# Token numbers of four expert blocks found on chip, note scatters split around the gathers, weight loads held for the first rows

## The diff under test

Two more blocks (the third and fourth) get their token numbers on chip, into a tile `found`. GpSimd issues four notes, the third block's gather, four notes, the fourth block's gather and the other eight notes. The low part that GpSimd made in routing is made by VectorE. SyncE's loads of the second expert's weights and all behind them wait until the rows of the first two blocks have landed. The comparison tiles move from `gl` and `act_` to `xa[0]`.

```diff
@@ SyncE
             sp.wait_ge(planned, 1)
+            for s in range(2):
+                sp.wait_ge(gathered[s], 16)
             n = trips(sp)
...
@@ VectorE
+            def find_next(b):
+                step(dve.tensor_scalar(shifted[:, :, :], posf[:, :, :], -float(b * P), None, ALU.add))
+                dve.wait_ge(ids_ready, b)
+                find(b, shifted)
+
             find(0, posf)
-            step(dve.tensor_scalar(posf1[:, :, :], posf[:, :, :], -float(P), None, ALU.add))
...
-            dve.wait_ge(ids_ready, 1)
-            find(1, posf1)
+            find_next(1)
...
+            low_in_route(IN_ROUTE[0])
             low_in_route(IN_ROUTE[1])
             x_lo(0, 0)
-            for p in IN_ROUTE[2:]:
-                low_in_route(p)
+            low_in_route(IN_ROUTE[2])
+            find_next(2)
+            low_in_route(IN_ROUTE[3])
+            number_tokens(2)
             x_lo(1, 1)
+            find_next(3)
+            number_tokens(3)
             for tile in xa:
                 dve.memset(tile[:, :], 0.0).then_inc(cleared, 1)
...
@@ GpSimd
-            p = IN_ROUTE[0]
-            pool.wait_ge(ring.w_high, p + 1)
-            pool.tensor_tensor(ring.wl[p % RING][:, :, :], ring.raw[p][:, :, :], ring.wh[p % RING][:, :, :].bitcast(F32),
-                               ALU.subtract).then_inc(ring.w_low, 1)
...
-            for s in range(2):
-                pool.wait_ge(cleared, 2)
-                pool.wait_ge(ids_ready, s + 1)
-                pool.indirect_dma_start(xg[s][:, :], None, h2d[:, :],
-                                        bass.IndirectOffsetOnAxis(ap=ids_x[s][:, 0:1], axis=0), **rows).then_inc(gathered[s], 16)
+            pool.wait_ge(cleared, 2)
+            gather_found(0)
+            gather_found(1)
             pool.wait_ge(consts, CONSTS)
             pool.wait_ge(emptied, 16)
             pool.wait_ge(d, marks["entry"])
-            for q in range(2):
-                for t in range(NT):
-                    pool.indirect_dma_start(slots[:, :], bass.IndirectOffsetOnAxis(ap=pos[:, q, t:t + 1], axis=0),
-                                            entry[:, q, t, :], None).then_inc(placed, 16)
+            note(0, range(0, 4))
+            pool.wait_ge(x_turned, 1)
+            gather_found(2)
+            note(0, range(4, NT))
+            pool.wait_ge(x_turned, 2)
+            gather_found(3)
+            note(1, range(NT))
             pool.wait_ge(placed, 16 * 2 * NT)
-            for s in range(2):
-                pool.wait_ge(gathered[s], 16)
-                load_ids(ids_x[s], s + 2, ids_x_loaded[s])
             load_ids(ids_o[0], 0, ids_o_loaded[0])
-            for s in range(2):
-                pool.wait_ge(x_turned, s + 1)
-                gather(s, 16)
+            load_ids(ids_x[0], 4, ids_x_loaded[0])
             pool.wait_ge(cleared, 4)
             fetch(0, 16)
...
@@ TensorE
+            def between(j):
+                if j == 1:
+                    turn_x(1, 1, 16)
+                    sum_ids(2)
...
             turn_x(0, 0, 16)
-            up(0, 0, FIRST, FIRST, lambda: turn_x(1, 1, 16))
+            up(0, 0, FIRST, FIRST, between)
+            sum_ids(3)
             turn_a(0)
```

More of the change, by code:

```diff
@@ L51 @@
 PAIRS = UP_PAIRS + DOWN_PAIRS
+FOUND = 4
 @contextmanager
@@ L1701, in route_and_experts @@
         posf = sb("rt_posf", [P, 2, NT])
-        posf1 = sb("rt_posf1", [P, 2, NT])
+        shifted = sb("rt_shifted", [P, 2, NT])
+        found = sb("rt_found", [P, FOUND], I32)
         pos = sb("rt_pos", [P, 2, NT], I32)
@@ L1732, in route_and_experts @@
         yp = c.enter_context(nc.psum_tensor("ex_yp", [P, D], F32))
-        ids_ps = c.enter_context(nc.psum_tensor("rt_ids", [P, 2, 2], F32))
+        ids_ps = c.enter_context(nc.psum_tensor("rt_ids", [P, FOUND, 2], F32))
         prod = xa[1][:, 0:2 * NT * EXPERTS].rearrange("p (k t e) -> p k t e", k=2, t=NT)
@@ L1737, in route_and_experts @@
         slot = xa[1][:, 768:1024].rearrange("p (t e) -> p t e", t=NT)
-        at_spot = [t[:, :].bitcast(BF16).rearrange("p (t s) -> p t s", t=NT) for t in (gl, act_)]
-        cmp = xa[0][:, 0:EXPERTS * NT].rearrange("p (e t) -> p e t", e=EXPERTS)
+        at_spot = [xa[0][:, k * HALF:(k + 1) * HALF].bitcast(BF16).rearrange("p (t s) -> p t s", t=NT) for k in range(2)]
+        cmp = xa[1][:, 512:768].rearrange("p (e t) -> p e t", e=EXPERTS)
         ranks = yp[:, 0:NT * EXPERTS].rearrange("p (t e) -> p t e", t=NT)
@@ L1886, in number_tokens @@
                 dve.wait_ge(ids_summed, b + 1)
-                dve.tensor_scalar(ids_x[b][:, 0:1], ids_ps[:, b, 0:1], ids_ps[:, b, 1:2], float(T), ALU.add,
+                dve.tensor_scalar(found[:, b:b + 1], ids_ps[:, b, 0:1], ids_ps[:, b, 1:2], float(T), ALU.add,
                                   ALU.add).then_inc(ids_ready, 1)
+            def find_next(b):
+                step(dve.tensor_scalar(shifted[:, :, :], posf[:, :, :], -float(b * P), None, ALU.add))
+                dve.wait_ge(ids_ready, b)
+                find(b, shifted)
             find(0, posf)
-            step(dve.tensor_scalar(posf1[:, :, :], posf[:, :, :], -float(P), None, ALU.add))
             step(dve.scalar_tensor_tensor(bcmp[:, :], bend[:, :], bcol[:, 0:1], stride[:, :], ALU.is_le, ALU.mult))
@@ L1915, in low_in_route @@
             def low_in_route(p):
-                dve.wait_ge(ring.w_low, p)
                 dve.wait_ge(ring.w_high, p + 1)
@@ L2039, in scatter, with gather_found, note @@
                                         xa[s][:, :], None, **rows).then_inc(scattered[s], 16)
-            for s in range(2):
-                pool.wait_ge(cleared, 2)
-                pool.wait_ge(ids_ready, s + 1)
-                pool.indirect_dma_start(xg[s][:, :], None, h2d[:, :],
-                                        bass.IndirectOffsetOnAxis(ap=ids_x[s][:, 0:1], axis=0), **rows).then_inc(gathered[s], 16)
+            def gather_found(b):
+                pool.wait_ge(ids_ready, b + 1)
+                pool.indirect_dma_start(xg[b % 2][:, :], None, h2d[:, :],
+                                        bass.IndirectOffsetOnAxis(ap=found[:, b:b + 1], axis=0), **rows).then_inc(gathered[b % 2], 16)
+            def note(q, tiles):
+                for t in tiles:
+                    pool.indirect_dma_start(slots[:, :], bass.IndirectOffsetOnAxis(ap=pos[:, q, t:t + 1], axis=0),
+                                            entry[:, q, t, :], None).then_inc(placed, 16)
+            pool.wait_ge(cleared, 2)
+            gather_found(0)
+            gather_found(1)
             pool.wait_ge(consts, CONSTS)
@@ L2065, in _ @@
                                     xa[1][:, :], None, **rows).then_inc(scattered[1], 16)
-            pool.wait_ge(gathered[0], 32)
-            load_ids(ids_x[0], 4, ids_x_loaded[0])
             pool.wait_ge(planned, 1)
@@ L2081, in _ @@
                     pool.sem_inc(wait_carrier, 1)
-                    gather(s, it * 16 + 32)
+                    gather(s, it * 16 + 16)
                     pool.wait_ge(gathered[1 - s], it * 16 + 32 + 16 * s)
@@ L2095, in _ @@
                 pool.sem_inc(wait_carrier, 1)
-            pool.wait_ge(ids_x_loaded[0], n * 16 + 32)
+            pool.wait_ge(ids_x_loaded[0], n * 16 + 16)
             pool.sem_inc(wait_carrier, 1)
@@ L2229, in up @@
                     products((r0 + j) % RING, (gp[:, :], upp[:, :]), (xh[s], xl[s]), j * PAIR, j, j == UP_PAIRS - 1, g_made)
-                    if j == 1 and between is not None:
-                        between()
+                    if between is not None:
+                        between(j)
             def down(b, s, skipped=0):
@@ L2253, in _ @@
                     b = it * 2 + s
-                    up(b + 1, 1 - s, position(b, 0), place(s, 0), lambda: turn_x(b + 2, s, it * 16 + 32))
+                    up(b + 1, 1 - s, position(b, 0), place(s, 0), lambda j: turn_x(b + 2, s, it * 16 + 32) if j == 1 else None)
                     down(b, s)
```

## The program it belongs to

```python
# 4 groups of 8 experts, two experts per token within its best group; blocks of 128 slots
pos = pstart[se] + (jnp.arange(n_assign, dtype=jnp.int32) - start[se])
slot_tok = jnp.full((n_blocks * MOE_BLOCK,), n_tok, jnp.int32).at[pos].set(stok)
blk_expert = jnp.clip(jnp.searchsorted(pend, jnp.arange(n_blocks) * MOE_BLOCK, side='right'), 0, N_EXPERTS - 1)
xb = h_pad[slot_tok].reshape(n_blocks, MOE_BLOCK, d)
def expert_block(args):
    xi, e = args
    gu = xi @ w_up[e]
    g, u = jnp.split(gu, 2, axis=-1)
    return (jax.nn.silu(g) * u) @ w_down[e]
yb = lax.map(expert_block, (xb, blk_expert)).reshape(n_blocks * MOE_BLOCK, d)
contrib = yb[pos] * sgate[:, None].astype(yb.dtype)
return jnp.zeros((n_tok, d), h.dtype).at[stok].add(contrib)
```

## The kernel as it stood

| | |
|---|---|
| median of three runs | 1860.86 us |
| profiled execution, its own time | 1863.44 us |
| span of the profile | 1861.8 us |
| mean granted TensorE clock | 0.957 of full speed |
| busy: TensorE, VectorE, ScalarE, GpSimd | 1715.6, 1318.6, 824.4, 413.5 us |
| 1200 to 1225 us: TensorE busy, clock, DMA share | 5.73 us, 0.60, 0.67 |
| 1225 to 1250 us | 16.38 us, 0.72, 0.98 |
| 1250 to 1275 us | 8.06 us, 0.69, 0.99 |
| 1275 to 1300 us | 24.38 us, 0.90, 0.63 |
| 1300 to 1325 us | 25.00 us, 1.00, 1.01 |
| 1750 to 1775 us | 25.00 us, 1.00, 0.99 |

### Profiler output for the unedited kernel

How to read it: one execution, slowest core, us unless ns; L and a number is a source line. 1 busy time by engine, 2 the same in 40 slices (tenths; PEclk the granted TensorE clock), 3 DMA queues, 4 the chain that set the end, 5 groups by cost and what they waited for, 6 DMA issues and landing times. The chain is left out here.

```text
span 1861.8 us, 25577 instructions
## 1 busy us (share of the span) xinstructions
PE 1715.6 (92%) x8596; PEld 1421.3 (76%) x8596; DVE 1318.6 (71%) x1777; ACT 824.4 (44%) x968; POOL 413.5 (22%) x315
## 2 busy tenths in 40 slices
PE   6999989999999989999959897756999999999996
PEld 5777768787888868899958686645888888888874
DVE  4247895799991018777529943275999999999894
ACT  5355311221111225568620111234777777777773
POOL 1211230232222210000002100063333332333342
PEclk8999999999999989999959999968999999999998
DMA  4722341322222536648057423287999999999992
GB/s 158 203 102 102 136 148 47 122 100 91 102 102 91 147 101 124 146 107 180 18 206 290 180 87 124 100 307 297 380 387 381 383 372 359 374 365 379 373 374 86
DMA packets 131323, 378.39 MB, mean 203 GB/s; under 512 B 37311, under 2 KB 41407, under 8 KB 131116
## 3 DMA queue, kind: packets, MB, share of 16 engines
q1 hardware_dynamic: 113764, 350.91, 54.4%
q0 software_dynamic: 17488, 26.53, 4.0%
HBM read 336.48 MB, written 67.63 MB: 217 GB/s over the span
## 5 line engine op out<-in xcount | busy, mean ns | idle before, releaser
L1663 DVE TENSOR_TENSOR ex_wl<-ex_raw,ex_wh 128x2048 fp32r<-128x2048 f32 x191 | 435.7, 2286 | 43.5 <-ACT ex_wh L1659 43.0
L1659 ACT ACTIVATE ex_wh<-ex_raw 128x2048 fp32r<-128x2048 f32 x192 | 368.3, 1919 | 152.3 <-PE ex_upp L2218 62.5
L76 PE MATMUL sg_gp<-hT_hi,gs_wh 128*128 128x512 f32 x512 | 200.5, 392 | 3.2 <-PEq L65 3.2
L78 PE MATMUL sg_gp<-hT_hi,gs_wl 128*128 128x512 f32 x512 | 199.9, 390 | 0.0
L77 PE MATMUL sg_gp<-hT_lo,gs_wh 128*128 128x512 f32 x512 | 199.7, 390 | 0.0
L795 ACT ACTIVATE gs_wh<-gs_raw 128x1024 fp32r<-128x1024 f32 x30 | 31.8, 1061 | 263.1 <-PE sg_gp L78 263.1
L1178 DVE TENSOR_TENSOR_SCAN at_keep<-at_t 128x128 f32<-128x128 f32 (+7 forms) x32 | 43.2, 1350 | 127.9 <-POOL at_keep L1106 122.5
L740 POOL TENSOR_TENSOR gs_wl<-gs_raw,gs_wh 128x1024 fp32r<-128x1024 f32 x30 | 72.0, 2401 | 251.1 <-ACT gs_wh L795 251.1
L1274 PE MATMUL at_ops<-at_v,at_pT 128*128 128x65 f32 (+1 forms) x984 | 125.6, 270 | 0.0
L1274 PEld LDWEIGHTS at_ops<-at_v,at_pT 128*128 128x128 f32 x984 | 121.1, 193 | 0.8
L76 PEld LDWEIGHTS sg_gp<-hT_hi,gs_wh 128*128 128x128 f32 x512 | 96.5, 188 | 24.1 <-issue 4.3
(11 more groups left out here) (294 smaller groups left out, 3895.1 us busy)
## 6 DMA issues: line engine op xcount, KB each, us to landing
ex_raw<-in_w_expert_up SPq DMA_DIRECT2D x128, 1024.0 KB
ex_raw<-in_w_expert_down SPq DMA_DIRECT2D x64, 1024.0 KB
gs_raw<-in_w_gate SPq DMA_DIRECT2D x32, 512.0 KB
gatesT<-sg_go SPq DMA_DIRECT2D x32, 512.0 KB, 2.6
mg_g<-gatesT SPq DMA_DIRECT2D x8, 2048.0 KB
gs_raw<-in_w_qk SPq DMA_DIRECT2D x17, 512.0 KB
qkh<-pj_oh SPq DMA_DIRECT2D x17, 512.0 KB, 2.6
qkl<-pj_ol SPq DMA_DIRECT2D x17, 512.0 KB, 3.9
```

The costliest lines, as they stand in the source:

```text
L76: pe.matmul(out, a_hi, b_hi, start=(k == 0), stop=False)
L78: last = pe.matmul(out, a_lo, b_hi, start=False, stop=(k == len(lhs) - 1))
L1659: act.activation(ring.wh[r][:, :, :], ring.raw[slot][:, :, :], ACT.Copy).then_inc(ring.w_high, 1)
L1663: dve.tensor_tensor(ring.wl[r][:, :, :], ring.raw[slot][:, :, :], ring.wh[r][:, :, :].bitcast(F32), ALU.subtract).then_inc(ring.w_low, 1)
```

## Measured

The edit hardly moved the run time (-0.26%).

The changed kernel takes 1856.12 us (median of twelve runs, 1853.10 to 1857.52), the kernel before 1859.68 us (twelve runs, 1858.63 to 1862.17). The ratio is 0.9974, with a 95% interval of 0.9965 to 0.9982: faster, by 3.6 us by the medians and 4.8 us by the ratio, where 12 were forecast. The profiled execution took 1857.07 us, with a span of 1855.0 us.

What follows compares the result with a forecast made beforehand. TensorE in the expert blocks was taken as the bound once first rows and weights arrive. TensorE going on near 1286.5 instead of 1299.6 us gave 13 us, less 1 for slower scatters and loads: 1849 us, range 1843.5 to 1856.5.

Steps and rivals of the forecast that it cites:

- Routing earlier by 4.8 us: In routing, VectorE's 5.20 us compare loses its overlap with GpSimd's low part, so everything behind comes about 4.8 us earlier.
- The 16.3 us wait for the third block's rows gone: TensorE's 16.3 us wait before the third block's transpose goes, as its rows are gathered before most scatters.
- A new wait at the first add, leaving 12 us: VectorE's first add waits for output rows; TensorE goes on near 1286.5 instead of 1299.6: 13 us, less 1.
- "The queue should refill within the new stall, and the shift lasts to the end": Weight queue behind routing: VectorE's ring wait held it 71.3 us in 100, so later-started weights catch up and the gain stays.
- The hold: At the start of the weight loads: held weights start some 6 us later, expected to be caught up within the new stall.
- the round trip of output rows: Last note to first output-row fetch: 16.05 us before, 2.7 of them two gathers now gone; fetch near 1274.5, landed near 1282.

## Afterwards

### Why the prediction missed: the lead came smaller, and the weight stream did not let it last

The change made the kernel 0.9974 of its time (0.9965 to 0.9982), 3.6 us less by the medians and 4.8 by the ratio; 12 us less were forecast, with 1849 us and a range from 1843.5 us. "Lead" below is how much earlier than in the kernel before TensorE transposes a block's activations, each kernel counted from its last router result. The lead was 8.2 us at the third block, where 12 were forecast, and 4.4 us at the last.

The main cause of the shortfall is that the weight stream had no room in the loop. The 16 DMA engines, which bring 6 MB of weights for each block, were busy 0.97 to 1.01 of the time from 1300 to 1800 us. So the stream could neither catch up what late adds had cost it nor keep the pace of an earlier TensorE. With half of every sixth weight load left out, the lead grew to 20.9 us and the time fell to 1840.48 us. The rest of the shortfall, 3.8 us, was lost at the first add. Point by point:

- **Routing earlier by 4.8 us: right.** Without GpSimd's low part beside it, VectorE's compare took 0.42 instead of 5.20 us. With that move alone, in the kernel before, the time fell to 0.9977 (0.9968 to 0.9986): as much as with the whole change. The Trainium skill, GPSIMD Engine Reference, "1. Specifications", lists SBUF interfaces that GpSimd shares with VectorE, with contention where VectorE has two SBUF inputs; the trace agrees, with twelve times the duration for such a compare.
- **The 16.3 us wait for the third block's rows gone: right.** TensorE ended the second block's up products 22 us earlier (transposes at 1267.84 instead of 1289.83 us).
- **A new wait at the first add, leaving 12 us: the right mechanism, the cost too small.** The forecast had the fetch of the first output rows issued near 1274.5 us and TensorE going on near 1286.5. The last note went out at 1262.84 us, 1.8 us later than forecast, and from it to the fetch took 15.3 us, not 13.4. VectorE could add at 1285.35 us, and TensorE went on at 1288.88 us, 2.4 us later than forecast, after a wait of 11.3 us. The forecast also left out the clock behind such a wait: it was 0.50 of full speed (the 1.2 GHz level) from 1288.80 to 1292.00 us. The 36 matmuls of 512 columns from there to the next transposes took 10.38 us, where they took 8.40 us at full clock in the kernel before. With the first fetch issued right behind the last note, the wait fell to 3.3 us, the lead at the third block rose to 15.6, and the time fell to 1850.61 us.
- **"The queue should refill within the new stall, and the shift lasts to the end": the step that failed.** It took the 71.3 us in 100 that SyncE's queue waited for buffers as slack of the stream. They only say that a load is issued when a buffer comes free. The row that bore on it was the DMA share, 1.01 from 1300 to 1325 us in the kernel before, with TensorE full: both were at their limit. From 1700 to 1800 us the kernel before already had 29.8 us of ScalarE's waits for weights. The changed kernel had as many, 30.2 us, but there they reached TensorE, which waited 3.9 us for activations in this stretch, against 0.3 us before. Its 26th to 31st block took 18.8 to 19.4 us instead of 17.81, and the lead fell from 9.0 to 4.4 us. With the fewer weight bytes it did not fall: 17.83 us a block to the end. A lead of 18.8 us at the 18th block, from the earlier first fetch, fell to 9.0.
- **The hold: not shown to cost anything.** Without it the weights started 10 us earlier, but the buffers were full sooner and the DMA share fell to 0.62 from 1275 to 1300 us; the time was 0.9963 (0.9949 to 0.9977), not clearly other than with it.
- **Not foreseen: the round trip of output rows goes on holding VectorE.** Between 1300 and 1460 us it waited 16.6 us in six adds, and the 6th, 9th and 12th block took 20.39, 19.36 and 19.16 us. The lead fell from 8.2 to 5.1 us by the 12th block, where shorter blocks alone would have raised it to 11. The forecast followed the round trip for the first block only.
- **Not foreseen: the tiles moved.** The new tile of token numbers puts the stationary operands at another address, and a block takes 17.81 instead of 18.12 us. In the kernel before, the move alone gave 0.9981 (0.9972 to 0.9990). Most of what it gives TensorE up to the 25th block is taken back by the stream.

The parts do not add: the low part alone gave 4.2 us, the placement alone 3.3 us, and the whole change, which has both, 3.6.

What stays open is why the changed kernel is slower than the same kernel with the old placement of its tiles, got by one unused tile of 32 bytes (1850.88 us, 0.9948, 0.9934 to 0.9962). There the lead of 9.0 us at the third block did last, with 9.3 us at the last one: a stream at its limit is enough to lose a lead, but need not lose this one. The traces show how they differ: with the old placement VectorE had no waits for output rows behind the first, and more weights had come by the 25th block (about 1.1 MB by 1700 us). But two of the other kernels with the new placement, the one without the hold and the one with fewer bytes, had no such waits either, so the shorter spacing alone does not bring them about. One difference comes ahead of them: from 1260 to 1270 us the changed kernel's DMA engines moved 287 GB/s at full share, and those of the old placement 413, of the earlier first fetch 408, of fewer bytes 394 and of no hold 393. The changed kernel's first two fetches of output rows were then issued at 1278.11 and 1292.67 us, those with the old placement at 1276.00 and 1288.79 us. That this slower stretch made the late adds is not shown, and each rate is from one execution.

### What to carry to other kernels

A lead that is won at the start of a long loop lasts only where every stream of the loop has room, or where nothing delays the stream on the way. Where the DMA share is 1.0 and the busiest engine is full too, an earlier compute engine can use up the buffered data and then run at the stream's pace; a queue's waits for free buffers are no slack. Look also for a cheap part in a change of many: moving one low part gave the whole measured gain here.

### What the hardware showed that was not expected

The address of TensorE's stationary operands seems to change the spacing of float32 matmuls. With the tiles `ex_xh`, `ex_xl`, `ex_ah` and `ex_al` at 32 modulo 64 bytes, a block of 72 matmuls of 512 columns and its transposes takes 18.12 us, and at 0 modulo 64 it takes 17.81. It turned both ways with one unused 32-byte tile. In the kernel before, these two matmuls are 12 steps apart, 0.233 us each:

```profile
1546.07 0.39 PE L2216 MATMUL ex_upp<-ex_wh,ex_xh 128*128 128x512 f32 x1
...
1548.87 0.39 PE L2216 MATMUL ex_upp<-ex_wh,ex_xh 128*128 128x512 f32 x1
```

and so are these two of the changed kernel, 0.228 us each:

```profile
1545.70 0.39 PE L2232 MATMUL ex_upp<-ex_wh,ex_xh 128*128 128x512 f32 x1
...
1548.44 0.39 PE L2232 MATMUL ex_upp<-ex_wh,ex_xh 128*128 128x512 f32 x1
```

The unused tile moved others too, so that it is these four is inferred, not shown.

The same DMA share can stand for different rates. From 1260 to 1270 us the changed kernel moved 276 and 298 GB/s,

```profile
1260.00:1265.00 5.00, 5.00 (x23) 4.10 (x23) 4.81 (x5) 4.24 (x3) 4.28 (x3) 1.00 1.00 276
1265.00:1270.00 5.00, 5.00 (x26) 4.13 (x25) 4.13 (x2) 3.81 (x3) 0.00 (x0) 1.00 1.02 298
```

and with its tiles moved by one unused tile of 32 bytes, in the same stretch and with nearly the same work, 419 and 407:

```profile
1260.00:1265.00 5.00, 5.00 (x23) 3.99 (x23) 4.75 (x5) 4.22 (x3) 4.26 (x3) 1.00 1.03 419
1265.00:1270.00 5.00, 5.00 (x25) 4.09 (x24) 4.12 (x2) 3.67 (x2) 0.00 (x0) 1.00 1.03 407
```

What slows the engines there is not settled. The Trainium skill, SBUF — State Buffer, "The DMA setup-cost knee", puts the limit on the SBUF side at 436 GB/s and the HBM bandwidth of a core lower, at about 358. Here stretches of 50 us from 1300 us on, while all weights were streaming, ran at 357 to 398 GB/s, most of them above 365, with one core at work and the weights coming from HBM. So the first figure agrees with the traces, and the second is exceeded.
